# RWKV sequence in 64x64 head blocks with stacked rows, compact sample states, and an earlier cache copy

## What was changed

The prompt state becomes eight 64x64 blocks, without a mask. For each chunk the keys of both kinds are stacked on the 128 rows (X), and so are the two value sides (UV), so that one matmul for a head adds both products. The inverse itself stays as it is; its last product goes to the rows that the stacking wants. Sample states are kept as pairs of 64x64 blocks for two samples; their scaled copy (made by GpSimd) is turned into PSUM, the two write products are added there, and the result is copied out. The copy of the second window cache is issued in the inverse's block, that of the first at the start of the sequence. In the diff, "..." also stands for removed lines, which the listing above shows.

```diff
+    X = t2[:, 0:TT * 2 * A_WIDTH].rearrange("p (i q n) -> p i q n", i=TT, q=2)
+    bks = t2[:, TT * 2 * A_WIDTH:].rearrange("p (j n) -> p j n", j=4)
+    UV = e.sb("uv", [P, 2, TT, A_WIDTH], c=c)
+    vs = e.sb("v_sample", [NDEC, A_WIDTH], c=c)
+    g2s = e.sb("g2_sample", [P, 4, HD], c=c)
+    T = (alT, X, bks, UV, vs, g2s)
...
+            for ck in range(NCHUNK):
+                u, q, t = 5 + ck, ck % 2, slice(ck * CHUNK, (ck + 1) * CHUNK)
+                pe.wait_ge(tr_taken, u - 1)
+                for j in range(4):
+                    for src, at_half in ((k_, q), (b2, 1 - q)):
+                        i = pe.matmul(ps[64 * at_half:64 * at_half + 64, u % 2, j * P:(j + 1) * P], src[:, j, t], e.ident[:, :],
+                                      start=True, stop=True)
+                i.then_inc(tr_mm, 1)
...
+            for kind, src in enumerate((b2, k_)):
+                v.tensor_tensor(keys_s[:, kind].rearrange("p j (b t) -> p j b t", t=4), src[:, :, SEQ:NT].rearrange("p j (b t) -> p j b t", t=4),
+                                pc[:, :, 8:16].unsqueeze(3).to_broadcast([P, 4, 8, 4]), ALU.mult).then_inc(be_done, 1)
...
     with nc.Block() as block:
         @block.sync
         def _(sp):
-            pass
+            e.keep_cache(sp, 1)
...
+    SN = e.sb("state_rows", [P, NP, DEC_BATCH, HD], c=c2)
...
+    U_BANK, AT_BANK, Y_BANK, S_BANK, IN_BANK, X_BANK = 0, 2, 4, 5, 6, 7
...
+            for p in range(NP):
+                sp.dma_start(SN[:, p], e.L["state_a_wkv"][:, 2 * p:2 * p + 2].rearrange("b h i j -> (h i) b j")).then_inc(s_in[p], 16)
+            e.keep_cache(sp, 0)
+            for p in range(NP):
+                sp.wait_ge(so_done, p + 1)
+                e.store(sp, e.O["a_wkv_sample"][e.l][:, 2 * p:2 * p + 2].rearrange("b h i j -> (h i) b j"), SO[:, :, :], s_stored)
...
+            def scores(ck):
+                if ck:
+                    pe.wait_ge(at_done, ck)
+                q, t = ck % 2, slice(ck * CHUNK, (ck + 1) * CHUNK)
+                for p, hh in HEADS:
+                    for src, half in ((kap, q), (b2, 1 - q)):
+                        last = pe.matmul(ps[rows(half), AT_BANK + hh, p * CHUNK:(p + 1) * CHUNK], src[rows(hh), p, t], rho[rows(hh), p, t],
+                                         start=True, stop=True)
                 last.then_inc(at_mm, 1)
 
             def sample_scores():
...
+                for p, hh in HEADS:
+                    for kind, src in enumerate((b2, kap)):
+                        row = 64 * hh + 32 * kind
+                        last = pe.matmul(ps[row:row + 32, X_BANK, p * NDEC:(p + 1) * NDEC], src[rows(hh), p, SEQ:NT], rho[rows(hh), p, SEQ:NT],
+                                         start=True, stop=True)
                 last.then_inc(da_mm, 1)
 
             def turn_in(p):
...
+                pe.wait_ge(s_in[p], 16)
                 if p:
...
+                    pe.wait_ge(t_done, p)
+                for b in range(4):
+                    last = pe.transpose(ps[:, IN_BANK, b * P:(b + 1) * P], SN[:, p, 2 * b:2 * b + 2, :].rearrange("p b j -> p (b j)"), e.ident[:, :])
                 last.then_inc(t_mm, 1)
 
...
             def sample_reads(p):
...
+                pe.wait_ge(t_done, p + 1)
                 pe.wait_ge(gm_done, p + 1)
                 if p:
...
+                    pe.wait_ge(so_done, p)
+                else:
+                    pe.wait_ge(da_done, 1)
+                for b in range(4):
+                    for kind in range(2):
+                        for hh in range(2):
+                            row = 64 * hh + 32 * kind
+                            last = pe.matmul(ps[row:row + 32, X_BANK, 0:HD], gm[p % 2][:, 2 * kind + hh, b, :], SS[p % 2][:, b, hh * HD:(hh + 1) * HD],
+                                             start=(b == 0), stop=(b == 3 and kind == 0), skip_group_check=True)
                 last.then_inc(du_mm, 1)
 
+            def sample_values(p):
+                pe.wait_ge(du_done, p + 1)
+                if p == 0:
+                    pe.wait_ge(da_done, 1)
+                    pe.wait_ge(v_done, 1)
+                for hh in range(2):
+                    row = 64 * hh + 32
+                    last = pe.matmul(ps[row:row + 32, X_BANK, 0:HD], ats[rows(hh), p, :], USV[rows(hh), p, :], start=False, stop=True,
+                                     skip_group_check=True)
+                last.then_inc(dy_mm, 1)
+
             def sample_writes(p):
...
+                pe.wait_ge(sd_done, p + 1)
+                pe.wait_ge(bm_done, p + 1)
+                pe.wait_ge(dy_done, p + 1)
+                for b in range(4):
+                    pe.matmul(ps[:, X_BANK, b * P:(b + 1) * P], SD[p % 2][:, b, :], e.ident[:, :], start=(b == 0), stop=False,
+                              is_transpose=True, skip_group_check=True)
                 for hh in range(2):
...
+                    last = pe.matmul(ps[rows(hh), X_BANK, :], USV[rows(hh), p, :], bkm[p % 2][rows(hh), :, :], start=False, stop=True,
+                                     skip_group_check=True)
                 last.then_inc(x_mm, 1)
 
+            scores(0)
             sample_scores()
+            turn_in(0)
             for ck in range(NCHUNK):
                 tile, q = ck // 2, ck % 2
...
+                t, to = slice(ck * CHUNK, (ck + 1) * CHUNK), rows(1 - q)
                 pe.wait_ge(s_done, ck + 1)
...
+                for p, hh in HEADS:
+                    last = pe.matmul(ps[to, U_BANK + hh, p * HD:(p + 1) * HD], g1[rows(hh), p, t], ST[rows(hh), p, :], start=True, stop=True)
                 last.then_inc(u_mm, 1)
+                if ck:
+                    pe.wait_ge(y_done, ck)
+                for p, hh in HEADS:
+                    pe.matmul(ps[rows(hh), Y_BANK, p * CHUNK:(p + 1) * CHUNK], ST[rows(hh), p, :], rho[rows(hh), p, t],
+                              start=(p == 0), stop=False, skip_group_check=True)
+                if ck + 1 < NCHUNK:
+                    scores(ck + 1)
                 if q == 0 and tile:
...
+                    sample_writes(tile - 1)
+                pe.wait_ge(u_done, ck + 1)
+                for p, hh in HEADS:
+                    f = slice((2 * p + hh) * HD, (2 * p + hh + 1) * HD)
+                    last = pe.matmul(ps[rows(hh), S_BANK, p * HD:(p + 1) * HD], X[:, tile, q, f], UV[:, q, tile, f], start=True, stop=True)
+                last.then_inc(s_mm, 1)
+                pe.wait_ge(at_done, ck + 1)
+                for p, hh in HEADS:
+                    h = 2 * p + hh
+                    last = pe.matmul(ps[rows(hh), Y_BANK, p * CHUNK:(p + 1) * CHUNK], UV[:, q, tile, h * HD:(h + 1) * HD], at[ck % 2][:, h, :],
+                                     start=False, stop=True, skip_group_check=True)
+                last.then_inc(y_mm, 1)
+                if q == 0:
                     sample_reads(tile)
...
                 else:
...
+                    sample_values(tile)
+                    if tile + 1 < NP:
+                        turn_in(tile + 1)
+            sample_writes(NP - 1)
             pe.wait_ge(s_done, NCHUNK + 1)
+            pe.wait_ge(u_done, NCHUNK)
             for p in range(4):
...
+                last = pe.transpose(ps[0:HD, U_BANK, p * P:(p + 1) * P], ST[:, p, :], e.ident[:, :])
             last.then_inc(f_mm, 1)
...
+                to = rows(1 - q)
                 v.wait_ge(u_mm, ck + 1)
...
+                v.tensor_tensor(by_head(UV[to, q, tile, :]), two_banks(to, U_BANK), by_head(g2[to, tile, :]), ALU.add).then_inc(u_done, 1)
+                if q:
                     v.wait_ge(du_mm, tile + 1)
...
+                    for hh in range(2):
+                        R = slice(64 * hh, 64 * hh + NDEC)
+                        i = v.tensor_tensor(USV[R, tile, :], ps[R, X_BANK, 0:HD], g2s[R, tile, :], ALU.add)
+                    i.then_inc(du_done, 1)
+                if ck + 1 < NCHUNK:
+                    masked_scores(ck + 1)
+                v.wait_ge(s_mm, ck + 1)
+                v.wait_ge(s_done, ck + 1)
+                D(v, v.tensor_tensor(ST[:, :, :], ST[:, :, :], ps[:, S_BANK, 0:256].rearrange("p (a d) -> p a d", a=4), ALU.add))
+                v.tensor_tensor(ST[:, :, :], ST[:, :, :], pc[:, :, ck:ck + 1].to_broadcast([P, 4, HD]), ALU.mult).then_inc(s_done, 1)
...
+            g.wait_ge(dup_done, 1)
+            read_rows(0)
+            read_rows(1)
+            write_rows(0)
+            g.wait_ge(dd_done, 1)
+            for p in range(NP):
+                scaled_states(p)
+                if p + 1 < NP:
+                    write_rows(p + 1)
+                if p + 2 < NP:
+                    read_rows(p + 2)
...
```

More of the change, by code:

```diff
@@ L107, in host_constants @@
     t = np.arange(P)
-    same = (t[:, None] // CHUNK) == (t[None, :] // CHUNK)
     c = {}
@@ L118, in host_constants @@
     c["ident64"] = r64 == c64
-    c["upto"] = same & (t[:, None] <= t[None, :])
+    c["upto"] = r64 <= c64
     lv = []
@@ L134, in host_constants @@
```

(189 more changed lines are left out.)

176 lines of the change are left out of this document (54 added, 122 removed).

## The program it belongs to

```python
def step(s, inp):
    r_t, k_t, v_t, w_t, kk_t, a_t = inp
    s = (s * w_t[:, :, None, :]
         - jnp.einsum('bhij,bhj->bhi', s, kk_t)[..., None] * (kk_t * a_t)[:, :, None, :]
         + v_t[..., None] * k_t[:, :, None, :])
    return s, jnp.einsum('bhij,bhj->bhi', s, r_t)

s_last, y = lax.scan(step, s0.astype(jnp.float32), ...)
```

## Baseline

| | |
|---|---|
| time, median of 3 runs | 2815.02 us |
| span of the profiled execution | 2820.8 us |
| TensorE busy | 2507.6 us (89%) |
| VectorE busy | 1257.8 us (45%) |
| ScalarE busy | 903.7 us (32%) |
| GpSimd busy | 185.8 us (7%) |
| sequence, first layer | from 287 us |
| sequence, second layer | from 1689 us |

### Profiler output for the unedited kernel

How to read it: one execution, slowest core, us unless ns; L and a number is a source line. 1 busy time by engine, 2 the same in 40 slices (tenths; PEclk the granted TensorE clock), 3 DMA queues, 4 the chain that set the end, 5 groups by cost and what they waited for, 6 DMA issues and landing times. The chain is left out here.

```text
span 2820.8 us, 57975 instructions
## 1 busy us (share of the span) xinstructions
PE 2507.6 (89%) x24330; PEld 2239.9 (79%) x24330; DVE 1257.8 (45%) x1932; ACT 903.7 (32%) x1396; POOL 185.8 (7%) x276
## 2 busy tenths in 40 slices
PE   3978989898999689999959789898989996899998
PEld 3868879676999477999858689795769985769998
DVE  4454443343666543333344644423436664433333
ACT  1432012443333443322124320125433334432221
POOL 0012110110011000000000220101001110000000
PEclk9989779999999899999979897799999998999999
DMA  4200613248223159565231007122482230686561
GB/s 142 75 17 4 218 46 102 77 128 292 71 81 92 34 133 257 187 222 206 83 115 60 18 4 228 57 88 69 143 284 72 84 95 19 159 231 224 191 229 63
DMA packets 267506, 345.53 MB, mean 122 GB/s; under 512 B 32116, under 2 KB 225878, under 8 KB 265656
## 3 DMA queue, kind: packets, MB, share of 16 engines
q1 hardware_dynamic: 245384, 328.13, 37.0%
q10 hardware_dynamic: 21856, 13.63, 1.8%
HBM read 322.65 MB, written 102.68 MB: 151 GB/s over the span
## 5 line engine op out<-in xcount | busy, mean ns | idle before, releaser
L411 PE MATMUL ps<-x_hi,w_hi 128*128 128x272 f32 x2304 | 685.7, 298 | 47.8 <-DVE w_lo L391 40.6
L411 PE MATMUL ps<-x_hi,w_lo 128*128 128x272 f32 x2304 | 676.6, 294 | 0.0
L411 PE MATMUL ps<-x_lo,w_hi 128*128 128x272 f32 x2304 | 675.2, 293 | 0.0
L411 PEld LDWEIGHTS ps<-x_hi,w_hi 128*128 128x128 f32 x2304 | 446.1, 194 | 59.7 <-issue 36.6
L391 DVE TENSOR_TENSOR w_lo<-ring,w_hi 128x1024 fp32r<-128x1024 f32 (+4 forms) x194 | 254.4, 1327 | 467.0 <-ACT w_hi L381 446.3
L411 PEld LDWEIGHTS ps<-x_lo,w_hi 128*128 128x128 f32 x2304 | 446.3, 194 | 0.9
L411 PEld LDWEIGHTS ps<-x_hi,w_lo 128*128 128x128 f32 x2304 | 445.3, 193 | 0.0
L381 ACT CAST w_hi<-ring 128x1024 fp32r<-128x1024 f32 (+4 forms) x194 | 214.1, 1126 | 173.8 <-PE ps L447 57.4
L460 PE MATMUL ps<-w_hi,x_hi 128*128 128x256 f32 (+1 forms) x480 | 136.6, 284 | 14.5 <-DVE x_lo L2777 14.5
L460 PE MATMUL ps<-w_hi,x_lo 128*128 128x256 f32 (+1 forms) x480 | 137.0, 285 | 0.0
L460 PE MATMUL ps<-w_lo,x_hi 128*128 128x256 f32 (+1 forms) x480 | 136.0, 283 | 0.0
(11 more groups left out here) (383 smaller groups left out, 4554.6 us busy)
## 6 DMA issues: line engine op xcount, KB each, us to landing
ring<-in_w_in_dram SPq DMA_DIRECT2D x44, 1024.0 KB, 5.5
ring<-in_w_in_dram SPq DMA_DIRECT2D x62, 512.0 KB, 4.1
c_rows<-in_cache_c_kv_dram SPq DMA_DIRECT2D x40, 768.0 KB, 14.4
out_c_kv_sample_dram<-in_cache_c_kv_dram SPq DMA_DIRECT2D x16, 1524.0 KB, 17.1
pages_early<-in_cache_b_k_dram SPq DMA_DIRECT2D x80, 256.0 KB, 3.6
pages_early<-in_cache_b_v_dram SPq DMA_DIRECT2D x80, 256.0 KB, 6.9
c_rows<-in_cache_c_kv_dram SPq DMA_DIRECT2D x32, 384.0 KB, 10.9
pages_more<-in_cache_b_k_dram SPq DMA_DIRECT2D x32, 256.0 KB, 3.8
```

The costliest lines, as they stand in the source:

```text
L411: last = pe.matmul(o[:, half, 0:HALF], self.w[w][:, i % 2, k, c * P:(c + 1) * P], self.x[x][:, k, half * HALF:(half + 1) * HALF], start=(k ...
```

## Timing with the edit

The edit saved 4.5% of the run time.

The changed kernel takes 2690.69 us (median of 4 runs, 2688.23 to 2695.4) beside 2815.53 us of the kernel before (4 runs): a ratio of 0.9547, 95% interval 0.9527 to 0.9567. That is 125 us less, against 112 us forecast; 2690.69 us lies inside 2675 to 2738 us. The profiled execution has a span of 2686.8 us.

A forecast was written before the change was run, and what follows sets the result against it. TensorE's matmuls were taken to bound the RWKV sequence: 58 us gained per layer, about 2 us per layer lost to stacked turns, nothing for the copy, in all 112 us less, so 2703 us, range 2675 to 2738 us.

The forecast's parts named there:

- TensorE bounds the stage: RWKV sequence, once per layer: TensorE busy 116.55 of 121 us and 118.85 of 123 us, so its matmuls set the length.
- The losing case: RWKV sequence: new waits between engines stand in line, slow GpSimd behind; stage 130 us, kernel 2830 us; chance of slower 0.02.
- The new sequence is 67 us long, by 45 us of passes and 22 us of waits: RWKV sequence per layer: TensorE's sum about 45 us, plus 10, 5 and 7 us of allowances, about 67 us.
- The prompt's: RWKV sequence: 48 matmuls of 64 columns per chunk, 384 in all, at 0.066 us each, 25 us.
- the samples': RWKV sequence: turns, short reads and wide writes take about 4.4 us per pair of heads, 17.5 us in all.
- 10 us of VectorE's chain: RWKV sequence: each chunk waits for an addition, mask and two state operations; 1.2 us exposed per chunk, 10 us.
- 5 us for the first load: RWKV sequence: 5 us allowed for the first state load, added to TensorE's sum.
- 7 us for the end: RWKV sequence: 7 us allowed for the last writes and stores, added to TensorE's sum.
- price of 0.066 us for a matmul in the inverse: Inverse: 1754 records in 57.87 busy us, two records per matmul, 0.066 us each; used to price the sequence's 64x64 blocks.
- The copy costs nothing in the inverse: Inverse: the cache copy falls into a stretch with a DMA share of 0.02 and should cost nothing.
- The turns before the inverse: Ahead of the inverse: the stacked turns wait for one more product, costing about 2 us per layer.
- 58 us off the sequence: RWKV sequence: each layer gains 58 us from the shorter sequence of about 67 us.

## Looking back

### Why the prediction was right, and which of its terms were off

**The main cause.** The kernel got 125 us faster because TensorE, which set the length of the RWKV sequence, has shorter passes there that run side by side. They are not fewer: its matmul records in this stage rose from 900 to 1012 per layer, while blocks of 64 columns replaced blocks of 128. The sequence went from 128.8 to 48.0 us in the first layer and from 130.4 to 47.9 us in the second, with TensorE busy for 116.55 us before and 37.73 us after. With the sample part left out of both kernels the old sequence took 70.0 us and the new one 38.3 us: of the 80.8 us gained per layer, 49 us go with the samples (58.8 to 9.7 us; states kept as compact pairs, updated in PSUM and not turned back) and 32 us with the prompt (64x64 heads, both kinds of keys in one pass). Each of these two was run once, the clock (below) has its share in both figures, and no run separates the parts of the change within them. The copy's move did not bring this: in the old kernel it left the sequence at 131 us, and in the new kernel with the copy put back the sequence was 78.6 us, still 50 us under the old one.

**TensorE bounds the stage: right.** Removing the samples from the new sequence took 12.1 us from TensorE's busy time and 9.7 us from the length, so the passes still set most of it. The losing case that the prediction named, waits between the engines that stand in line chunk after chunk, did not come: in the new sequence TensorE waited 0.3 us for VectorE and 0.4 us for ScalarE, and the trace lists no wait of it for GpSimd.

**The new sequence is 67 us long, by 45 us of passes and 22 us of waits: too long in both terms.** From the first matmul to the last store it was 43.5 us (305.2 to 348.7 us), against 124.5 us before. The passes took 37.7 us. The prompt's were 25.6 us, where 25 were forecast; the samples' were 12.1 us and not 17.5, about 3.0 us for a pair and not 4.4; and those two forecasts add to 42.5 us, not to the 45 that the prediction went on with. The waits outside the passes were 5.8 us up to the last store (10.3 us up to the next stage's first matmul) and not 22: the prediction added 10 us of VectorE's chain, 5 us for the first load and 7 us for the end as if nothing ran under them. TensorE's wait for VectorE measured 0.3 us, the first load 1.7 us and the time from the last matmul to the end of the last store 1.3 us; 2.0 us more are a gap for which the trace shows no cause. VectorE's mask and additions run under the score and sample matmuls, and two chunks with a pair of samples repeat every 8.25 us (from 325.59 to 333.84 us, by VectorE's addition of the values). The step that failed is the sum of waits and, less so, the samples' price; the mechanism held.

The Trainium skill's page "TensorEngine Tiling (Array Packing)", section "Available Configurations", lists two independent tiles for blocks of 128x64 and four for 64x64. The trace agrees that such matmuls overlap: the eight state products of a chunk, 128 rows by 64 columns, give way to the next group after 0.52 us, which is 0.065 us each, where write matmuls of twice the columns on one set of 32 rows came 0.22 us apart.

**Part of the passes' gain is the clock, an estimate.** The granted clock, as a share of full speed a mean over its levels of 1.2 and 2.4 GHz, was 0.73 in the old sequence and 0.89 in the new one. 116.55 us at 0.73 would be 95.6 us at 0.89; so some 58 of the 78.8 us less busy time are passes and some 21 us the clock. No run here changed the clock alone. The prediction had no term for it; but it read its price of 0.066 us for a matmul in the inverse, at a clock of 0.87, so the faster clock stands in its forecast without a name.

**The copy costs nothing in the inverse: wrong, by 13.5 us per layer.** The low DMA share there (0.02) said that the queues were free, not that the stage could stand a copy. With the copy the inverse took 114.0 us, without it 100.5 us; moved alone into the old kernel's inverse it made that kernel 26 us slower (ratio 1.0097, 1.0075 to 1.0119). TensorE stood for 10.1 us in gaps in which the trace shows nothing that it waited for, while instruction packets arrived 5 to 10 us apart, and 3 to 8 us apart without the copy; during the copy the clock was 0.78, without it 0.91. The packets of that queue go with TensorE's work, one for 250 to 251 matmul and weight-load records in every kernel here, so fewer packets mean fewer records: 6 packets and 690 matmul records in 40.9 us beside the copy, 9 and 1135 in 39.6 us without it. The old sequence has only 900 in 128.7 us, and there the same copy was free. That the missing thing is instructions is read from these arrivals, and that the copy is the cause is shown by its removal.

The Trainium skill's page "Runtime: NRT & Kernel Launch", section "Instruction fetch mechanics", says that each engine's sequencer fetches blocks of 16 KiB by a DMA queue of its own and calls that cost mostly hidden. The trace agrees on the size (22 packets, 0.36 MB) and on the cost where the queues are idle, 1.0 us of such gaps in the inverse of before; beside the copy it does not, with gaps of 10.1 us, if these are missing instructions, as the arrivals suggest.

What in the copy delays the packets stays open. An instruction packet was under way for 0.9 to 1.5 us beside the copy and for 0.9 to 1.4 us without it, so what delays it lies before its start. In pieces of 8 KB, four times as many packets, the gaps were still 9.8 us and the inverse 113.4 us. A copy with only one part under way at a time, or on fewer DMA engines, wasn't tried.

**The move was still right for the new sequence.** With the copy put back there, the time was 2723 us: the sequence lost 30 us per layer, 10.1 us to gaps of the same kind and 17.7 us because the only output buffer for sample states waited 28.3 us for a store behind the copies, while the inverse gained 15 us.

**The turns before the inverse: 4.6 us, not 2.** The inverse began at 191.2 us, not at 186.6 us. The prediction's reason, that the stacked turns wait for one more product of the keys, did not show: that product ended at 179.2 us and the turns began at 182.5 us, right behind other matmuls. What the trace shows is that the first turns of this part start 2.1 us later (173.3 and not 171.2 us; VectorE now takes the values from PSUM in two halves of 0.69 us each, and 0.6 us were lost ahead of this part), that TensorE then waits 2.0 us and not 1.0 for a product of VectorE, which now makes the samples' keys first, and that the time from the first stacked turn to the inverse is 8.6 us where the turns that it replaces took 7.4 us. No run takes these apart.

**How the terms add up.** Per layer the prediction had 58 us off the sequence, 2 us of turns, and nothing for the copy: 56 us. Measured in the first layer: 81 us off the sequence, 13.5 us on the inverse, 4.6 us of turns: 63 us. The first projection matmul of the next stage moved from 415.9 to 353.2 us, which is the same 63 us. So it is partly luck that the total came near: 23 us per layer too little gain in the sequence stood against 16 us too little cost ahead of it.

### What to carry to other kernels

Where TensorE bounds a stage of small heads, don't count matmuls; look at their columns and at which rows and columns of the array they use: compact blocks that lie side by side, and stacked rows that join two products in one pass, took this stage from 129 to 48 us with more matmuls than before. A stretch with idle DMA queues is not free for a large copy when TensorE runs many small matmuls there; look for idle time of TensorE for which the trace shows no cause, and price the copy by leaving it out. Of the three places tried, this copy was free only where TensorE went through the fewest matmul records, 7 per us in the old sequence, and not in the inverse (29) or the new sequence (21). A shortened stage has to be asked again which of its stores then stand behind the copy.

### What was not expected of the hardware

A copy from memory to memory that touches none of TensorE's data slowed it by 13.5 us per layer: instruction packets of 16 KB came 5 to 10 us apart, not 3 to 8, beside a DMA share of 0.93, and TensorE stood for up to 5.69 us at a time, 10.1 us in all. With the copy's packets cut to a quarter the instruction packets still came 7 to 8 us apart and the gaps made 9.8 us.
